# Sums of the first tile group one per step, and the second half's root and scaling inside the first steps

### What is the reference?

```python
cond = jax.nn.silu(c)
for i in range(DEPTH):                              # DEPTH = 2
    mod = jnp.einsum("bd,de->be", cond, w_mod[i]) + b_mod[i]
    sh_m, sc_m, gt_m, sh_f, sc_f, gt_f = jnp.split(mod, N_MOD, axis=-1)
    ...
    x = x + gt_m[:, None, :] * y                    # y: the mixer's output
    h = modulate(rms_norm(x, norm_ffn_g[i]), sh_f, sc_f)
    x = x + gt_f[:, None, :] * sq_relu_mlp(h, ffn_w1[i], ffn_w2[i])

def sq_relu_mlp(h, w1, w2):                         # w1: 1024 x 4096
    u = jax.nn.relu(jnp.einsum("bsd,df->bsf", h, w1))
    return jnp.einsum("bsf,fd->bsd", u * u, w2)
```

### What was edited?

In layer 0, the mean, root, product and scaling of the second token half move from ahead of step 0 into steps 0 and 1, in the places that layer 1 has. The weight sums of group 0 and the token sums are no longer made four in a row but one per step, at the steps that `SUMS_AT` (tokens) and `ROWS_AT` (weights) name for each layer; in layer 1 the fourth token sum stands behind step 15. The token sums are made in another order, `h_t1` first, from `h_b11`, `h_b22` and `h_t1` alone. TensorE waits for each token sum ahead of its first use instead of for all four.

```diff
--- before.py
+++ after.py
@@ -290,6 +290,7 @@
         F2_SPLIT = (1, 0)
         F1_BASE, F2_BASE = (0, 112), (0, len(f2_items(F2_SPLIT[0])))
         U_BASE, MIX_BASE, WS_BASE, T_BASE1 = (0, 48), (0, 96), (0, 32, 64), (0, 4, 8)
+        SUMS_AT, ROWS_AT = ((4, 5, 7, 8), (13, 14, 15)), ((10, 11, 13, 14), (6, 7, 9, 12))
         MIX_VALUE = (4, 1, 2, 5, 6)
         F2_BANK = ((0, 1, 2, 3, 4, 5, 0, 1, 2, 3, 4, 5), (0, 1, 2, 3, 4, 5, 0, 1))
         POOL_BANK = ((0, 1), (4, 5))
@@ -576,10 +577,10 @@
                 for i in range(16):
                     act.wait_ge(sm["f1_ps"], F1_BASE[l] + 2 * i + 1)
                     A(u2[:, i, 256:512], ps[:, 2 * (i % 2), 0:256], ACT.Copy).then_inc(sm["relu_done"], 1)
-                    if l == 1 and i == 0:
-                        root(5)
-                    if l == 1 and i == 1:
-                        scaled(5)
+                    if i == 0:
+                        root((2, 5)[l])
+                    if i == 1:
+                        scaled((2, 5)[l])
                     if l == 1 and i == 7:
                         squares(6, range(4))
                     if l == 1 and i == 9:
@@ -595,10 +596,10 @@
                         act.wait_ge(sm["relu_done"], U_BASE[l] + 16 + 2 * m + n + 1)
                         A(dst, src, ACT.Square).then_inc(sm["u_free"], 1)
 
-            for q in (1, 2):
-                squares(q)
-                root(q)
-                scaled(q)
+            squares(1)
+            root(1)
+            scaled(1)
+            squares(2)
             ffn(0)
             for q in (3, 4):
                 squares(q)
@@ -1051,8 +1052,6 @@
                 wo(2, c)
             for k in range(1, KC):
                 square_sum(2, k)
-            mean_square(2)
-            normed(2)
 
             def ffn_out(l, i):
 
@@ -1090,32 +1089,27 @@
                 V.scalar_tensor_tensor(xT[:, c, lo:hi], ps[:, POOL_BANK[half][c % 2], lo:hi], small[:, 9, c:c + 1], xT[:, c, lo:hi], mul, add) \
                     .then_inc(sm["x_done"], 1)
 
-            def row_sums(l, g):
+            def row_sum(l, g, i):
 
                 s, value = ring1_landed(("g1", l, g))
-                dve.wait_ge(r1_in[s], value)
                 a11, a12, a21, a22 = (ring1[s][:, 1024 * i:1024 * i + 1024] for i in range(4))
                 n = WS_BASE[l] + 4 * g
-                if g:
-                    dve.wait_ge(sm["f1_ps"], F1_BASE[l] + 32 + 10 * g - 4)
-                V.tensor_tensor(h_s1, a21, a22, add).then_inc(sm["ws_ready"], 1)
-                V.tensor_tensor(a21, a11, a21, sub).then_inc(sm["ws_ready"], 1)
-                dve.wait_ge(sm["ws_ready"], n + 2)
-                V.tensor_tensor(a11, h_s1, a11, sub).then_inc(sm["ws_ready"], 1)
-                dve.wait_ge(sm["ws_ready"], n + 3)
-                V.tensor_tensor(a12, a12, a11, sub).then_inc(sm["ws_ready"], 1)
-
-            def first_sums(l):
-
-                n = T_BASE1[l]
+                dst, x, y, op = ((h_s1, a21, a22, add), (a21, a11, a21, sub), (a11, h_s1, a11, sub), (a12, a12, a11, sub))[i]
+                if i == 0:
+                    dve.wait_ge(r1_in[s], value)
+                    if g:
+                        dve.wait_ge(sm["f1_ps"], F1_BASE[l] + 32 + 10 * g - 4)
+                if i >= 2:
+                    dve.wait_ge(sm["ws_ready"], n + i)
+                V.tensor_tensor(dst, x, y, op).then_inc(sm["ws_ready"], 1)
+
+            def first_sum(l, i):
+
+                dst, x, y, op = ((h_t1, h_t1, h_b11, sub), (h_t2, h_b22, h_t1, sub), (h_t3, h_t2, h_b11, sub), (h_t4, h_b21, h_t2, sub))[i]
                 dve.wait_ge(sm["h_done"], 8 * (2, 6)[l] + 8)
-                V.tensor_tensor(h_t3, h_b22, h_t1, sub).then_inc(sm["t_ready"], 1)
-                dve.wait_ge(sm["t_ready"], n + 1)
-                V.tensor_tensor(h_t1, h_t1, h_b11, sub).then_inc(sm["t_ready"], 1)
-                dve.wait_ge(sm["t_ready"], n + 2)
-                V.tensor_tensor(h_t2, h_b22, h_t1, sub).then_inc(sm["t_ready"], 1)
-                dve.wait_ge(sm["t_ready"], n + 3)
-                V.tensor_tensor(h_t4, h_b21, h_t2, sub).then_inc(sm["t_ready"], 1)
+                if i:
+                    dve.wait_ge(sm["t_ready"], T_BASE1[l] + min(i, 2))
+                V.tensor_tensor(dst, x, y, op).then_inc(sm["t_ready"], 1)
 
             def ffn_first(l):
 
@@ -1129,10 +1123,10 @@
                         mod_piece(24 + i)
                     if (l, i) in MOD_AT:
                         mod_columns(MOD_AT[l, i])
-                    if l == 1 and i == 0:
-                        mean_square(5)
-                    if l == 1 and i == 1:
-                        normed(5)
+                    if i == 0:
+                        mean_square((2, 5)[l])
+                    if i == 1:
+                        normed((2, 5)[l])
                     if l == 1 and 2 <= i < 6:
                         pool(1, i - 2)
                     if l == 1 and 5 <= i < 9:
@@ -1148,10 +1142,12 @@
                         mean_square(6)
                     if l == 1 and i == 11:
                         normed(6)
-                    if i == 13:
-                        row_sums(l, 0)
-                    if i == 14:
-                        first_sums(l)
+                    if i in ROWS_AT[l]:
+                        row_sum(l, 0, ROWS_AT[l].index(i))
+                    if i in SUMS_AT[l]:
+                        first_sum(l, SUMS_AT[l].index(i))
+                if l:
+                    first_sum(l, 3)
                 for m in range(16):
                     b, b5, b6, b7, b4, b3 = F1_BASE[l] + 32 + 5 * m, *(ps[:, (5 * m + i) % 6, 0:256] for i in range(5))
                     done = MIX_BASE[l] + 6 * m
@@ -1161,7 +1157,8 @@
                     dve.wait_ge(sm["f1_ps"], b + 2)
                     V.tensor_tensor(mix[0], u2[:, m, 256:512], b6, add).then_inc(sm["mix_done"], 1)
                     if m % 2 and m < 15:
-                        row_sums(l, m // 2 + 1)
+                        for i in range(4):
+                            row_sum(l, m // 2 + 1, i)
                     dve.wait_ge(sm["f1_ps"], b + 3)
                     dve.wait_ge(sm["mix_done"], done + 1)
                     V.tensor_tensor(mix[1], mix[0], b7, add).then_inc(sm["mix_done"], 1)
@@ -1805,7 +1802,6 @@
                         norm(6)
                 pe.wait_ge(sm["h_done"], 8 * (2, 6)[l] + 8)
                 pe.wait_ge(sm["u_free"], U_BASE[l] + 16)
-                pe.wait_ge(sm["t_ready"], T_BASE1[l] + 4)
                 for m in range(16):
                     g, j = divmod(m, 2)
                     w = landed(("g1", l, g)).rearrange("p (i k n) -> p i k n", i=4, k=4)
@@ -1813,6 +1809,8 @@
                     for n, (src, x, sums) in enumerate(((s1, h_t1, 1), (w[:, 0], h_t2, 3), (w[:, 2], h_t3, 2), (w[:, 3], h_t4, 0), (w[:, 1], h_b22, 4))):
                         if sums:
                             pe.wait_ge(sm["ws_ready"], WS_BASE[l] + 4 * g + sums)
+                        if m == 0 and n < 4:
+                            pe.wait_ge(sm["t_ready"], T_BASE1[l] + n + 1)
                         i = 5 * m + n
                         if i >= 6:
                             pe.wait_ge(sm["mix_done"], MIX_BASE[l] + 6 * ((i - 6) // 5) + MIX_VALUE[(i - 6) % 5])
```

### What did one profiled run look like?

One profiled execution on the slowest core, in us unless ns is written; L12 is line 12 of the kernel. 1 busy time (PEld: TensorE's weight loads), 2 busy tenths in 40 slices (PEclk: granted clock), 3 DMA queues, 4 the chain that ended last, 5 costly groups with the idle time before them and its releaser, 6 DMA issues.

```text
span 2742.5 us, 26344 instructions
## 1 busy us (share of the span) xinstructions
PE 2551.3 (93%) x10815; PEld 1496.5 (55%) x10815; DVE 1060.8 (39%) x1864; ACT 478.0 (17%) x992; POOL 123.3 (4%) x232
## 2 busy tenths in 40 slices
PE   8999899999999999999969998898999969998898
PEld 4467787478888888555533333333455533333333
DVE  5764664314666654335651221112235551221112
ACT  2432121002212101224510000001124510000000
POOL 1310000100000000010000000000000000000000
PEclk9999999999999999999989999999999989999999
DMA  9623656632334324220248999999020249999997
GB/s 335 220 94 108 215 177 176 202 97 79 106 105 121 81 62 142 74 94 31 97 183 352 402 409 406 413 420 411 34 95 29 105 180 362 404 402 410 413 421 308
DMA packets 181543, 601.73 MB, mean 219 GB/s; under 512 B 8832, under 2 KB 123184, under 8 KB 156848
## 3 DMA queue, kind: packets, MB, share of 16 engines
q1 hardware_dynamic: 163392, 544.59, 52.2%
q0 software_dynamic: 16736, 51.20, 5.8%
q10 hardware_dynamic: 1296, 4.25, 0.4%
HBM read 593.72 MB, written 6.29 MB: 219 GB/s over the span
## 4 chain that ended last, share of the span: by engine, by line
PE 75%; DMA 19%; DVE 4%; ACT 1%; issue 1%; SPq 0%; POOL 0%; DVEq 0%; ACTq 0%
DMA arena<-in_w_down 18%; PE ps L1820 10%; PE ps L1839 8%; PE ps L2297 8%; PE ps L1862 7%; PE ps L2309 6%; PE ps L1973 5%; PE ps L2221 4%; PE ps L1792 3%; PE ps L1967 3%; PE ps L1692 2%; PE ps L1741 2%; PE ps L1716 2%; PE ps L1986 2%; PE ps L2141 2%; PE ps L2320 1%
## 5 line engine op out<-in xcount | busy, mean ns | idle before, releaser
L2297 PE MATMUL ps<-arena 128*64 128x512 f32 x2048 | 456.8, 599 | 25.9 <-DMA arena<-in_w_up 24.2
L2297 PEld LDWEIGHTS ps<-arena 128*64 128x64 f32 x2048 | 149.5, 138 | 317.0 <-issue 267.1
L2309 PE MATMUL ps<-arena 128*64 128x512 f32 x1024 | 243.8, 633 | 55.9 <-DMA arena<-in_w_down 54.5
L1820 PE MATMUL ps<-arena 128*128 128x256 f32 x1280 | 282.7, 384 | 13.2 <-DVE arena L1127 13.2
L1820 PEld LDWEIGHTS ps<-arena 128*128 128x128 f32 x1280 | 246.8, 193 | 48.4 <-issue 13.9
L1839 PE MATMUL ps<-arena 128*128 128x256 f32 (+1 forms) x768 | 222.1, 451 | 1.4 <-ACT arena L596 1.4
L2309 PEld LDWEIGHTS ps<-arena 128*64 128x64 f32 x1024 | 85.0, 145 | 212.3 <-issue 210.6
L1862 PE MATMUL ps<-arena 128*128 128x256 f32 x896 | 193.6, 379 | 0.0
L1839 PEld LDWEIGHTS ps<-arena 128*128 128x128 f32 x768 | 145.5, 190 | 74.7 <-issue 59.8
L1862 PEld LDWEIGHTS ps<-arena 128*128 128x128 f32 x896 | 170.2, 190 | 23.1
L1612 DVE TENSOR_SCALAR arena<-ps,arena 128x512 f32<-128x512 f32 x32 | 22.6, 747 | 282.3 <-PE ps L2309 282.3
(11 more groups left out here) (401 smaller groups left out, 2776.5 us busy)
## 6 DMA issues: line engine op xcount, KB each, us to landing
arena<-in_w_gate SPq DMA_DIRECT2D x64, 2048.0 KB, 44.3
arena<-in_w_up SPq DMA_DIRECT2D x64, 2048.0 KB, 40.5
arena<-in_w_down SPq DMA_DIRECT2D x64, 2048.0 KB, 38.7
arena<-in_ffn_w SPq DMA_DIRECT2D x24, 2048.0 KB, 9.5
arena<-in_w_mod POOLq DMA_DIRECT2D x80, 512.0 KB, 5.2
arena<-in_ffn_w SPq DMA_DIRECT2D x32, 1024.0 KB, 7.6
arena<-in_w_in SPq DMA_DIRECT2D x10, 1536.0 KB, 11.5
arena<-in_w_mod SPq DMA_DIRECT2D x4, 2048.0 KB, 20.0
```

Source lines behind the costliest of these rows:

```text
L1820: ins = mm(ps[:, i % 6, 0:256], src[:, k, P * j:P * j + P], x[:, k, :], start=(k == 0), stop=(k == 3))
L2297: ins = mm(ps[CAP * half:CAP * half + CAP, bank, :], xsT[:, 4 * q + k, :], wv[:, k, 512 * half:512 * half + 512], start=(q == 0 and k == 0 ...
L2309: ins.append(mm(ps[CAP * par:CAP * par + CAP, YE_BANK[half], :], hT2[par][:, k, CAP * q:CAP * q + CAP], w[par][0][:, k, 512 * half:512 * h ...
```

### How fast was the old version?

| | before |
|---|---|
| time, median of 3 (lowest to highest) | 2738.97 us (2737.97 to 2740.61) |
| the profiled execution: its own time / its span | 2744.29 us / 2742.5 us |
| mean granted TensorE clock | 0.974 |
| PE (TensorE matmuls) busy | 2551.3 us, 93% of the span |
| DVE (VectorE) busy | 1060.8 us, 39% |
| ACT (ScalarE) busy | 478.0 us, 17% |
| chain that ended last | PE 75%, DMA 19%, DVE 4% |
| all matmuls of the first part (L1792, 512) | 115.4 us busy, 5.2 us idle before them, ended by DVE L1127 |
| all matmuls of the second part (L1820, 1280) | 282.7 us busy, 13.2 us idle before them, ended by DVE L1127 |

### Did it help?

The edit hardly moved the run time (-0.41%).

| | before | after |
|---|---|---|
| time, median of 5 beside each other (lowest to highest) | 2740.61 us (2737.97 to 2742.22) | 2727.11 us (2725.89 to 2732.37) |
| ratio, 95% interval | | 0.9959 [0.9946, 0.9973] |
| span of the profiled execution | 2742.5 us | 2725.3 us |
| mean granted TensorE clock | 0.974 | 0.976 |
| matmuls of the first part (512): busy, idle before | 115.4 us, 5.2 us | 112.6 us, 1.2 us |

The kernel is faster by 0.41%, 11 us by the ratio (2740.61 x 0.0041), with an interval from 7 to 15 us; the two medians differ by 13.5 us. The traces are of single executions: that of the kernel before took 2744.29 us, longer than any of its five here, that of the changed one 2727.11 us, so they differ by 17.2 us. Besides the idle time, the busy time of the same matmuls fell, by 2.8 and 5.5 us.

What follows compares the result with a forecast made beforehand. TensorE was taken to set the end where the change acts, stopping only for late VectorE handovers. Layer 0's start and end and layer 1 sum to -3.6 - 6.7 + 1.4 = -8.9 us: 2738.97 - 8.9 = 2730.1 us, range 2726.0 to 2735.0.

Steps and rivals of the forecast that it cites:

- the list of gaps: TensorE's waits before: layer 0 5.2 us ahead of step 2 and 7.8 us ahead of the second part; layer 1 5.4 us.
- the price of a gap: Each TensorE gap removed or added was counted at its own length: -3.6 and -6.7 us in layer 0, +1.4 in layer 1.
- every gap is VectorE's doing: Where the change acts, TensorE runs its steps without a gap except where VectorE hands something over late.
- layer 0's norm inside steps 0 and 1: Layer 0, start: ScalarE's eight scalings behind two modulation pieces stop TensorE some 1.6 us at step 4; gain 3.6 us.
- a sum fits into each step: Layer 0, end: a 1.2 us sum per step, 1.1 us stays, gain 6.7 us; layer 1, end: gain 4.2 us.
- layer 1's early weight sum: Step 6 of layer 1: VectorE waits for weights landing about 735.2 us; the fourth pooling product gets a 5.6 us gap.
- the way to no gain: VectorE's layer 1 delay reaches the second part, layer 0 meets its loads; about 9 us return, 2739 us; within 0.2%: 0.17.
- 5.2 - 1.6 = 3.6: Layer 0, start: the 5.2 us gap ahead of step 2 goes, a 1.6 us stop at step 4 comes; gain 3.6 us.
- 7.8 - 1.1 = 6.7: Layer 0, end: of the 7.8 us gap ahead of the second part only 1.1 us stays; gain 6.7 us.
- +1.4 us from gaps alone: Layer 1: new 5.6 us gap at the fourth pooling product less 4.2 us gained at the end; a loss of 1.4 us.
- later stages shift with it: Stages after this one wait for what it hands on and should shift with it, so the whole -8.9 us reaches the time.

### Why the direction and the range were right and the sum too small

The prediction was 2730.1 us (-8.9 us), in a range of 2726.0 to 2735.0; the kernel took 2727.11 us, a ratio of 0.9959 to the kernel before (-11 us), and 0.9952 (-13 us) when it was measured again. Direction, range and the list of gaps held. One step failed, the price of a gap. That the time came inside the range is in part luck: the stages as traced shrank by 16.1 us, which from 2738.97 us would be 2722.9 us, outside it.

**Main cause.** TensorE bounds the two feed-forward networks, and the change takes two waits of TensorE for VectorE out of layer 0 almost whole: 5.2 us became 1.2, and 7.8 became 1.0. With them go two stretches behind the gaps in which TensorE ran at half clock (granted clock 0.50, now 1.00). Layer 0's first product takes 203.9 us in place of 220.6 (-16.7). Of that -10.8 us are the gaps and -5.9 us the slow stretches. In layer 1 the change takes one gap (5.4 to 1.0 us) and makes another (5.6 us); it takes 213.0 us in place of 212.4.

**That TensorE bounds this part and every gap is VectorE's doing: right.** With the norm alone moved the first product of layer 0 was 8.3 us shorter and the kernel 8.0 us faster (ratio 0.9971); with layer 0's sums alone made one per step it was 9.7 us shorter and the kernel 8.2 us faster (0.9970).

**That layer 0's norm inside steps 0 and 1 would still stop TensorE for about 1.6 us at step 4: right in mechanism, 0.4 too much.** TensorE stood 1.2 us there.

**That a sum fits into each step and 1.1 us stays ahead of the second part: right.** 1.0 us stayed in either layer.

**That layer 1's early weight sum would wait for its load and hold up the fourth pooling product by 5.6 us: right.** VectorE stood 11.2 us until it made this sum, for the load, and TensorE 5.6 us for VectorE. With the four weight sums of layer 1 at steps 9 to 12, after the load, that gap was gone, layer 1 took 205.6 us (-7.4), and the kernel was at 0.9919 of the one before, 22 us faster. The changed kernel leaves this on the table.

**That VectorE's delay in layer 1 could pass on into the second part there, and layer 0's shorter steps could meet their loads, the way to no gain: neither happened.** The gap ahead of layer 1's second part was 1.0 us, and in all of layer 0's first product no wait of TensorE was for a load (the longest were 1.2 and 1.0 us).

**That a gap costs its own length: wrong.** The terms for layer 0, "5.2 - 1.6 = 3.6" and "7.8 - 1.1 = 6.7", left out the clock. The profile of the kernel before showed it: on its page a matmul of 128 x 256 takes 379 ns on average at L1862, but 386 at L1792 and 384 at L1820, the two lines with gaps, and from 312 to 316 us the granted clock was 0.50. The stretches at 1.2 GHz cost 2.8 us behind the first gap and 3.1 us behind the second (the next 160 matmul records took 37.61 and 37.83 us, where 160 take 34.77 us at full clock). With these, and with the gaps as measured, the two terms are 6.8 and 9.8 us. That it is the clock and not the wait was shown by filling the two gaps with matmuls that nothing reads, sized to end 0.5 us before VectorE lets TensorE go on: TensorE had to wait for VectorE just as long, the clock stayed at 1.00, and layer 0 took 214.8 us in place of 220.6 (-5.8), the kernel 0.9984 [0.9973, 0.9994] of its time. The Trainium skill, page "TensorE: Matmul & The Clock Gate", section "Part 1: The HAM clock gate", says that the array has two levels, 1.2 GHz when idle and 2.4 GHz when busy; the traces agree, with 0.50 and 1.00.

**The same omission in layer 1 nearly cancelled.** The forecast was +1.4 us from gaps alone. As measured the gaps alone make +1.3. The removed one had also cost 2.4 us of slow clock (the 183 records behind it took 42.17 us, 39.7 at full clock), the new one cost 1.6 (3.53 us for a pooling product of 1.89). That makes +0.5 us, and the trace shows +0.6.

**That later stages shift with it: right in the traces.** From the start of layer 1's second product to the last matmul of the experts' down product the kernel before took 1823.0 us, the changed one 1822.2 and 1821.7. The two traced layers together make -16.1 us and the times -11 and -13; since that last stretch ran from 1817.9 to 1823.0 us in kernels that are alike in it, and the traced execution of the kernel before took 2744.29 us where the median of five was 2740.61, the difference can be scatter, but it isn't shown to be.

### What carries over to other kernels?

Where TensorE is the bound and stops for some microseconds, read the granted clock in the stretch behind the gap and add what the slow matmuls cost; here that was 20 to 60% on top of the gap. When bunched work on another engine is spread over the steps of a loop, check for each piece when its data can have landed: an engine works in order, so a piece put ahead of its load holds up everything behind it, and here that took 5.6 us of gap and 7.4 us in all.

### What did the runs show of the hardware?

- Gaps of 5.2, 5.4, 5.6, 6.0 and 7.8 us of TensorE in the two layers were each followed by a stretch of lowered clock (a mean of 0.50 to 0.62 over the first 4 us); those of 0.5, 1.0 and 1.2 us were not (1.00). Behind one of 3.3 us later in the kernel before (at 1109 us, with pauses of up to 1.3 us ahead of it) the mean over 4 us was 0.64, so a gap below 5 us can have this price too. Matmuls whose result nobody reads kept the clock at 1.00 as well as useful ones.
- The price of a slow stretch isn't fixed by the gap: behind the same gap of 7.8 us 3.1 us were lost in the kernel before and 1.5 us with the norm alone moved (160 records in 37.83 and 36.31 us, 34.77 at full clock), and behind the same gap of 5.4 us in layer 1 2.4 us before and 1.6 us with the norm alone moved (230 records in 51.55 us, 49.9 at full clock).
- A 128 x 128 by 256 float32 matmul of this kernel leaves two records, 216 ns apart at full clock: 22 such matmuls took 9.66 us, 11 took 4.91 us.
